# The sixth w_out slab in the modulation slabs' second home

### What does this kernel compute?

```python
mod = (c_act @ w_ada[l] + b_ada[l])[:, None, :]
sh1, sc1, g1, sh2, sc2, g2 = jnp.split(mod, N_MOD, axis=-1)
...
mixed = jnp.concatenate([pool_out, ret_out], axis=-1) @ w_out[l]
x = x + g1 * mixed
h2 = rmsnorm(x, norm2_g[l]) * (1.0 + sc2) + sh2
ffn = (jax.nn.silu(h2 @ w_gate[l]) * (h2 @ w_up[l])) @ w_down[l]
x = x + g2 * ffn
```

### Which lines change?

Slab 5 gets the place `o_X + 8192`, which was the second home of the modulation slabs and afterwards that of `h2m` and of the scratch (`junk`) of the second norm's square. Both of these move to `o_hT`, the slab's old place. The load of slab 5 now waits for the last modulation product, and no longer for the last gate group of the last head.

```diff
--- before.py
+++ after.py
@@ -792,13 +792,14 @@
     b1 = modT[:, 0, :]
 
 
-    wo = [ar.at(o_, (4096,), BF16) for o_ in (o_KV0 + 8192, o_W[0], o_W[2], o_W[1], o_CS, o_hT, o_hT + 8192, o_hT + 16384)]
+    wo = [ar.at(o_, (4096,), BF16) for o_ in (o_KV0 + 8192, o_W[0], o_W[2], o_W[1], o_CS, o_X + 8192, o_hT + 8192, o_hT + 16384)]
     o_x1 = o_hT + 3 * 8192
     x1 = [ar.at(o_x1 + i * 8192, (D,), F32) for i in range(3)]
     g1_bc = ar.at(o_hT + 6 * 8192, (D,), F32)
     ct = [ar.at(o_, (KC - 2, 256), BF16) for o_ in (o_KV0, o_hT + 7 * 8192)]
     tmpA = [ar.at(o_RT + i * 2048, (512,), F32) for i in range(2)]
-    h2m = ar.at(o_X + 8192, (KC, 128), BF16)
+    h2m = ar.at(o_hT, (KC, 128), BF16)
+    junk2 = ar.at(o_hT + 4096, (D,), BF16)
     b2 = modT[:, 3, :]
     assert o_SG + 8192 == o_SB and o_SB + 16384 == o_QT and o_KV1 + 16384 == o_SG
     o_T = [o_KV1, o_SG + 16384, o_SG, o_KV1 - 16384]
@@ -1246,7 +1247,7 @@
                 if prior:
                     w.wait_ge(*at(*prior))
                 w.wait_ge(*at("modmm", *MODS[-1]))
-                e.activation(out=junk, in_=x1[m % 3], func=AF.Square, accum_out=st(s_, 0)).then_inc(*done("act", "n2ss", m))
+                e.activation(out=junk2, in_=x1[m % 3], func=AF.Square, accum_out=st(s_, 0)).then_inc(*done("act", "n2ss", m))
                 w.wait_ge(*at("n2ss", m))
                 e.activation(out=st(s_, 1), in_=st(s_, 0), func=AF.Sqrt, scale=1.0 / D, bias=epsb).then_inc(*done("act", "n2sd", m))
 
@@ -1697,6 +1698,8 @@
                     w.wait_ge(*at(*plan.slab_end["q", NH - 1]))
                 elif i == 4:
                     w.wait_ge(*at("roped", "q", NH - 1, 3))
+                elif i == 5:
+                    w.wait_ge(*at("modmm", *MODS[-1]))
                 else:
                     w.wait_ge(*at(*g_last))
                 e.dma_start(out=wo[i], in_=w_out[i]).then_inc(*landed(f"dwo{i}", "wo", i))
```

### What did one profiled run look like?

How to read it: one execution, slowest core, us unless ns; L and a number is a source line. 1 busy time by engine, 2 the same in 40 slices (tenths; PEclk the granted TensorE clock), 3 DMA queues, 4 the chain that set the end, 5 groups by cost and what they waited for, 6 DMA issues and landing times.

```text
span 2943.3 us, 38935 instructions; the slowest of 8 cores (2921.7 to 2943.3 us)
## 1 busy us (share of the span) xinstructions
PE 2804.6 (95%) x15504; PEld 1392.7 (47%) x15504; DVE 861.7 (29%) x1564; ACT 604.9 (21%) x1213; POOL 132.8 (5%) x248
## 2 busy tenths in 40 slices
PE   1688999999989999999999999999999999999998
PEld 1344566666545444444444444444444444444443
DVE  2356554545546661111111111111101012121212
ACT  2334253535354331100000000000010001000000
POOL 0000000000000000000000000000000000000010
PEclk9899999999999999999999999999999999999999
DMA  9847566664464669546426436436422665959473
GB/s 215 205 82 141 118 125 139 129 126 105 106 142 169 238 181 164 112 75 111 86 54 112 85 61 113 77 61 110 87 55 75 207 243 182 311 180 319 169 254 137
DMA packets 81187, 416.64 MB, mean 142 GB/s; under 512 B 9840, under 2 KB 18160, under 8 KB 39792
## 3 DMA queue, kind: packets, MB, share of 16 engines
q0 software_dynamic: 35648, 241.71, 40.1%
q1 hardware_dynamic: 44784, 168.24, 16.9%
q10 hardware_dynamic: 576, 4.19, 0.5%
HBM read 495.37 MB, written 91.23 MB: 199 GB/s over the span
## 4 chain that ended last, share of the span: by engine, by line
PE 88%; DMA 4%; DVE 4%; issue 1%; ACT 1%; another core or an unknown queue 0%; DVEq 0%; SPq 0%; POOL 0%; ACTq 0%; POOLq 0%
PE ps L1051 41%; PE ps L1065 19%; PE ps L845 11%; PE ps L1021 7%; PE ps L932 3%; DMA arena<-x 2%; PE ps L1077 1%; DMA arena<-w_out 1%; PE ps L985 1%; PE ps L864 1%; PE ps L895 1%; DVE arena L1329 1%; PE ps L955 1%; DMA catT<-arena 1%; DVE arena L1498 1%
## 5 line engine op out<-in xcount | busy, mean ns | idle before, releaser
L1051 PE MATMUL ps<-arena 128*128 128x512 bf16 x5632 | 1216.1, 379 | 0.8 <-ACT arena L1241 0.8
L1051 PEld LDWEIGHTS ps<-arena 128*128 128x128 bf16 x5632 | 550.9, 98 | 664.8 <-issue 1.0
L1065 PE MATMUL ps<-arena 128*128 128x512 bf16 x2640 | 570.0, 379 | 0.0
L845 PE MATMUL ps<-arena 128*128 128x512 bf16 x1984 | 453.4, 384 | 17.8 <-DVE arena L1404 12.1
L1595 DVE TENSOR_TENSOR arena<-ps,arena 128x512 bf16<-128x512 f32 x176 | 121.6, 691 | 1051.3 <-PE ps L1051 1027.8
L1065 PEld LDWEIGHTS ps<-arena 128*128 128x128 bf16 x2640 | 258.3, 98 | 311.5
L1284 ACT ACTIVATE arena<-ps 128x512 f32<-128x512 f32 x176 | 105.1, 597 | 1082.7 <-PE ps L1051 978.8
L845 PEld LDWEIGHTS ps<-arena 128*128 128x128 bf16 x1984 | 191.6, 99 | 237.4 <-issue 30.9
L1021 PE MATMUL ps<-arena 128*128 128x512 bf16 x1024 | 229.6, 381 | 7.6 <-DMA arena<-w_out 7.6
L1621 DVE TENSOR_TENSOR arena<-ps,arena 128x512 f32<-128x512 f32 x64 | 44.0, 687 | 462.2 <-PE ps L1065 388.8
L1021 PEld LDWEIGHTS ps<-arena 128*128 128x128 bf16 x1024 | 98.7, 98 | 119.7 <-issue 10.0
(11 more groups left out here) (117 smaller groups left out, 1500.4 us busy)
## 6 DMA issues: line engine op xcount, KB each, us to landing
arena<-wsc POOLq DMA_DIRECT2D x80, 1024.0 KB, 5.9
arena<-w_ada POOLq DMA_DIRECT2D x48, 1024.0 KB, 10.9
arena<-x SPq DMA_DIRECT2D x28, 1024.0 KB, 11.8
arena<-w_gate POOLq DMA_DIRECT2D x22, 1024.0 KB, 12.5
arena<-w_up POOLq DMA_DIRECT2D x22, 1024.0 KB, 16.3
actd<-arena SPq DMA_DIRECT2D x88, 256.0 KB, 3.2
arena<-w_in POOLq DMA_DIRECT2D x20, 1024.0 KB, 16.1
wsc<-w_down POOLq DMA_DIRECT2D x20, 1024.0 KB, 28.0
```

The lines of the kernel that those rows point to most:

```text
L845: ins = e.matmul(PS[b][:, :], lhsT=sl[:, kc, fc * 128:(fc + 1) * 128], rhs=hT[tt][:, kc, :], start=(kc == 0), stop=(kc == KC - 1))
L1051: ins = e.matmul(PS[gb + which][:, :].rearrange("p (a b) -> p a b", b=128), lhsT=src[:, kc, jj * 128:(jj + 1) * 128], rhs=h2T[tt][:, :, kc ...
L1065: ins = e.matmul(PS[bo + m][:, :], lhsT=ch[:, i, m * 128:(m + 1) * 128], rhs=sl[:, i, :], start=(jg == 0 and i == 0), stop=(jg == NDS - 1 ...
```

### How fast was the old version?

| what | before |
|---|---|
| time, median of 3 runs | 2951.95 us (2950.78 to 2952.22) |
| the profiled execution: time, span | 2944.82 us, 2943.3 us |
| TensorE busy with matmuls | 2804.6 us (95%) |
| spans of the 8 cores | 2921.7 to 2943.3 us |
| w_out loads: count, size, median from issue to landing | 8, 1024 KB, 18.8 us |
| issued by SyncE at 836 to 838 us: x, catT, x | 1024, 896, 1024 KB |

### Did it help?

New time over old: 0.9972, so close to no change.

The changed kernel takes 0.9972 of the time before, 95% interval 0.9961 to 0.9983: 8.3 us less by the ratio, 5.0 to 11.5 us by its interval. The medians of 7 runs each are 2942.83 and 2950.59 us. Two of the changed kernel's seven runs were disturbed, one die of the chip running slower; the ratios leave such runs out, the medians do not.

What follows compares the result with a forecast made beforehand. TensorE bounds the kernel except for one hole at the fourth product, where about 9.4 us (7.6 wait, 1.8 clock) hang on the w_out landing. Landing 4 to 9 us earlier, 6.5 likeliest, gives 2945.5 us, range 2941 to 2951.

Steps and rivals of the forecast that it cites:

- slab 5 would be issued right behind slab 4: GpSimd's w_out loads: slab 5 issued at about 823.6 us, after slab 4, instead of at 836.83 us with slabs 6 and 7.
- The landing was to come 4 to 9 us earlier: Last w_out slabs before the first output block's fourth product: landing 4 to 9 us earlier, as 1 MB leaves the rush.
- the wait to fall to 0 to 3 us: TensorE's wait on w_out at the first output block's fourth product: from 7.6 us down to 0 to 3 us.
- about 1.8 us of lowered clock: Sixteen matmuls after the hole take 5.23 us where later groups take 3.45; part of the 1.8 us loss returns.
- the gain would reach the end: Behind the hole: all TensorE work without another hole, so the kernel ends 4 to 9 us earlier, 6.5 us likeliest.
- One term: w_out queue, idle 834.5 to 838 us: slab 5 fits 3.5 to 4 us there; 1 us or so spills over.
- The rush was put at 5.9 MB: Final loads: six transfers, 5.9 MB, share some 210 GB/s, so 1 MB less is worth about 5 us by bytes alone.
- The upper half of the range: Gain range 4 to 9 us; slab 7 may land where slab 6 did, nearly 10 us earlier.
- The rival: Earlier transfer crowds slabs 3 and 4; second or third product waits 5 us, end about 2959 us; slower 0.06.

### Why was the prediction right?

The main cause: in the kernel before, the last w_out slab landed 28.0 us after its issue (mean of eight cores) because three slabs, two blocks of x and one of catT were in flight at once (the rush), and TensorE stood still 5.2 to 8.5 us for it. Issuing one slab earlier, into a stretch where the DMA engines had been 0.74 busy, brought the landing to 23.5 us and the wait to 0 to 3.4 us. With the slab in its new place but issued late again, the wait was 5.2 to 8.1 us and the output projection took 256.4 us, for 257.1 us before and 250.2 us in the change. The early issue is the gain: by these means the new places can have brought at most 0.6 us of 6.8. With no slab moved but two of the other loads of the rush held back, the landing fell to 22.9 us and the wait to 0 to 3.7 us, so it is the loads in flight together that delayed the slab.

- The forecast was 2945.5 us, 4 to 9 us faster and 6.5 us likeliest, through an earlier landing. Measured: 0.9972 of before, 8.3 us with an interval of 5.0 to 11.5 us. By the profiles, the output projection is 6.8 us shorter by the mean of the cores, 4.95 us by the shorter wait and the rest by the matmuls behind it. The 1.5 us between the two figures lie within the interval.
- That slab 5 would be issued right behind slab 4 held: the two stand in one pair, where slab 5 had been issued with slabs 6 and 7, nearly 14 us later.
- The landing was to come 4 to 9 us earlier, the wait to fall to 0 to 3 us. By the mean of the cores it came 4.6 us earlier after its issue, and the issue half a microsecond earlier; the wait is 0 to 3.4 us, mean 1.7.
- That about 1.8 us of lowered clock hung on the same hole, and that a part of it would come back, held. Behind the 7.6 us hole the granted clock was 0.67 over the next 5.1 us and sixteen matmuls took 5.23 us; behind a 1.8 us hole it was 1.00 and they took 3.61 us. By the mean of the cores these sixteen matmuls went from 5.8 to 3.8 us, so that the clock gave back 2.0 us beside the 4.95 us of the wait. The Trainium skill, "TensorE: Matmul & The Clock Gate", section "What's actually happening", says that the array's clock has two levels, 1.2 and 2.4 GHz, chosen by how busy TensorE has been; the trace agrees, with 0.67 as the mean of a stretch that begins at 0.50 and ends at 1.00. Not every hole cost the clock: in two executions of the change, one core behind a wait of 3.4 us and one behind 2.5 us still needed 5.3 and 5.2 us for the sixteen matmuls, while four behind waits of 2.7 to 3.3 us needed 3.6 us. Why is open.
- That the gain would reach the end held on every core: behind the output projection each needs 1839.8 to 1840.1 us before and 1839.8 to 1840.0 us after.
- One term was mis-sized: that 3.5 to 4 of the 5 us of slab 5's transfer would fit ahead of the rush and about 1 us, or 0.2 MB at the rush's 210 GB/s, would spill. When slab 6 was issued, four cores had 0.02 to 0.03 MB left of the three slabs' 3.15 MB and four had 0.4 to 0.8 MB left, 0.3 MB by the mean. That the mean came near the forecast is luck, and the spill does not explain the wait that stayed: the four cores without it waited 1.0 to 3.4 us, the four with it 0 to 1.8 us. With slab 5 issued another 17 us sooner, while the DMA engines were idle, the landing fell by another 1.7 us, the wait to 0.25 us and the output projection to 248.4 us. So nearly all of the remaining wait did hang on when slab 5 was issued; by which way, on the cores without a spill, stays open.
- The rush was put at 5.9 MB. Its six loads are 6.2 MB in the units of the 210 GB/s, which changes none of the forecast's figures by more than they are rounded.
- The upper half of the range rested on slab 7 landing where slab 6 had, "nearly 10 us earlier". The place was about right but not the price: on the slowest core before, slabs 5, 6 and 7 landed 16.4, 25.0 and 29.3 us after their issues half a microsecond apart, so that slab 6 was less than 5 us ahead of slab 7. By the mean of the cores, slab 6 had taken 22.7 us from its issue, and slab 7, now the second of the pair, takes 23.5 us.
- The rival, that the early transfer would make the second or third product wait, did not come: on the slowest cores slab 4 took 14.1 us to land for 12.9, and the only wait on w_out is the one at the fourth product. The first block of x did land later, 13.2 us after its issue for 6.4, just as VectorE came to need it; on one other core VectorE waited 3.0 us for it.

### What carries over to other kernels?

When a product waits for the last of several loads issued together, look for the load whose place is free first and for a stretch in which the DMA engines stand idle, and issue it there; check on every core that it ends there too: here the same three loads had landed on four cores and were 0.4 to 0.8 MB short on the others. The load to move need not be of the engine whose load is waited for: holding two loads of another engine that were needed later brought the wait to 1.5 us here as well, until one of them became the next wait. And compare by stage on all cores: the output projection showed 6.8 us with a spread of 3 to 5 us, where the whole span moves by 20 us from core to core.

### What did the runs show of the hardware?

Landed megabytes are not a common price of transfers. Taking 1.97 MB of x and catT out of the rush brought slab 7 5.1 us forward (28.0 to 22.9 us); taking 1.05 MB of w_out out of it wholly, with the place the same, brought it 6.0 us (27.8 to 21.8 us), and 6.5 us with its own issue, which came 0.5 us sooner. A w_out slab is read as 32-bit and lands as 16-bit, so it reads 2.1 MB for the 1.05 MB that land; by bytes read, the two relieve the rush at 1.97 / 5.1 and 2.1 / 6.0 to 6.5, 0.39 and 0.32 to 0.35 MB per us, which is far nearer than the 0.39 and 0.16 to 0.18 by bytes landed. That the bytes read set the price was not tested by itself.

Loads of SyncE and GpSimd slow each other: with GpSimd's issues unchanged, holding two loads of SyncE took 5.1 us off slab 7; with slab 5 issued ahead of it, the first block of x landed 9.2 to 13.4 us after its issue, for 4.9 to 7.4 us. The Trainium skill, "DMA: Bandwidth & Descriptors", section "Issuing engines are not separate DMA queues", says that transfers run on the same 16 DMA engines and interleave whichever engine started them; the run agrees.

The rate of the same loads differs between the cores of one execution. From slab 3's issue to slab 6's in the changed kernel, the three slab loads moved 3.13 MB on core 4 and 2.42 MB on core 3, each in 16.9 us and with the DMA engines as busy (0.93 and 0.95). The four cores that reached the output projection first moved 3.12 to 3.13 MB, the other four 2.33 to 2.74 MB. The late cores loaded these slabs while the early ones were in their rush; that this is what slowed them was not tested.

The time at which a core reaches the output projection spreads over 20 us (825.9 to 846.0 us before), while what follows it differs by at most 0.3 us between cores. So the spread of the spans within an execution (2921.7 to 2943.3 us before) is nearly all spread of the opening; its cause was not looked into.
